# Normalised mix scaled ahead of the output projection, with six output weight buffers

**Profile.** How to read it: one execution, slowest core, us unless ns; L and a number is a source line. 1 busy time by engine, 2 the same in 40 slices (tenths; PEclk the granted TensorE clock), 3 DMA queues, 4 the chain that set the end, 5 groups by cost and what they waited for, 6 DMA issues and landing times.

```text
span 2238.0 us, 39932 instructions; the slowest of 8 cores (2215.1 to 2238.0 us)
## 1 busy us (share of the span) xinstructions
PE 2090.6 (93%) x13518; PEld 1240.4 (55%) x13665; DVE 969.3 (43%) x2123; ACT 821.0 (37%) x1481; POOL 405.6 (18%) x512
## 2 busy tenths in 40 slices
PE   5799999989999998785999998899999999999999
PEld 4344444444656665332444445677776666666666
DVE  3344443431267787685777764533333333100000
ACT  3455555433555555463777763311111111000000
POOL 1000000001034444574222223411110000000000
PEclk9999999999999999897999999999999999999999
DMA  9744434336478998588778765997786542345541
GB/s 190 186 128 132 119 112 123 103 87 125 84 114 138 156 147 146 105 183 161 123 134 145 133 113 123 205 163 133 133 144 116 102 76 39 101 118 133 138 120 49
DMA packets 119606, 284.15 MB, mean 127 GB/s; under 512 B 16368, under 2 KB 54640, under 8 KB 112752
## 3 DMA queue, kind: packets, MB, share of 16 engines
q0 software_dynamic: 43296, 160.45, 42.1%
q1 hardware_dynamic: 76112, 121.14, 20.4%
HBM read 398.44 MB, written 43.53 MB: 197 GB/s over the span
## 4 chain that ended last, share of the span: by engine, by line
PE 81%; DMA 9%; DVE 4%; issue 3%; ACT 2%; POOL 1%; another core or an unknown queue 0%; DVEq 0%; SPq 0%; ACTq 0%; POOLq 0%
PE bk L1567 10%; PE pS L1555 10%; PE bk L783 10%; PE pS L778 9%; PE pS L1585 8%; PE bk L925 8%; PE bk L1585 7%; PE bk L898 5%; DMA reg<-w_outc 4%; PE pS L791 2%; PE pS L811 2%; DMA reg<-x_ctx 2%; PE bk L915 1%; PE bk L719 1%; PE bk L838 1%
## 5 line engine op out<-in xcount | busy, mean ns | idle before, releaser
L1567 PE MATMUL bk<-hown,big 128*128 128x288 bf16 (+1 forms) x1664 | 244.8, 300 | 0.5 <-DMA big<-w_upc 0.5
L1555 PE MATMUL pS<-hown,big 128*128 128x288 bf16 (+1 forms) x1648 | 241.3, 300 | 1.5 <-ACT hown L1593 0.6
L778 PE MATMUL pS<-mix,reg 128*128 128x512 bf16 x953 | 220.8, 381 | 6.3 <-DVE reg L1144 4.9
L783 PE MATMUL bk<-reg,mix 128*128 128x512 bf16 x999 | 223.9, 380 | 1.3
L1555 PEld LDWEIGHTS pS<-hown,big 128*128 128x128 bf16 x1664 | 162.7, 98 | 65.8 <-issue 0.9
L1567 PEld LDWEIGHTS bk<-hown,big 128*128 128x128 bf16 x1664 | 162.8, 98 | 65.7 <-issue 0.8
L1609 ACT ACTIVATE big<-big 128x288 f32<-128x288 f32 (+1 forms) x104 | 49.0, 472 | 398.1 <-DVE big L1652 390.6
L925 PE MATMUL bk<-hown 128*128 128x512 bf16 x730 | 185.5, 381 | 1.0 <-issue 0.2
L1088 ACT ACTIVATE reg<-bk 128x512 bf16<-128x512 f32 (+3 forms) x209 | 104.1, 498 | 221.1 <-PE bk L838 191.8
L1585 PE MATMUL pS<-reg,mix 128*128 128x288 bf16 x1408 | 175.1, 286 | 0.0
L1070 ACT ACTIVATE reg<-pS 128x1024 bf16<-128x1024 f32 (+3 forms) x209 | 171.4, 821 | 6.3 <-PE pS L814 4.9
(11 more groups left out here) (167 smaller groups left out, 2848.9 us busy)
## 6 DMA issues: line engine op xcount, KB each, us to landing
reg<-x_ctx SPq DMA_DIRECT2D x30, 1024.0 KB, 6.2
big<-w_gatec POOLq DMA_DIRECT2D x44, 512.0 KB, 6.2
big<-w_upc POOLq DMA_DIRECT2D x44, 512.0 KB, 8.4
mix<-w_downc POOLq DMA_DIRECT2D x16, 1408.0 KB, 11.2
reg<-w_inc POOLq DMA_DIRECT2D x36, 512.0 KB, 12.1
reg<-w_outc POOLq DMA_DIRECT2D x32, 512.0 KB, 8.9
hown<-w_upc POOLq DMA_DIRECT2D x28, 512.0 KB, 6.9
reg<-k_keep SPq DMA_DIRECT2D x48, 256.0 KB, 6.3
```

Source lines behind the costliest of these rows:

```text
L778: ins = pe.matmul(out[:, :w_], lhsT=wk[a][:, k, :], rhs=hT[t % 2][:, k, :w_] if t < 8 else hown[:, k, 1040:1104], start=k == 0, stop=k == 15)
L783: ins = pe.matmul(out[:R, :], lhsT=lhs, rhs=wv[half][:, k, :], start=k == 0, stop=k == 15)
L1555: ins = pe.matmul(pA[k % 2][:, :n], lhsT=wg[f % 3][:, kc, :], rhs=rhs, start=kc == 0, stop=kc == 15)
L1567: ins = pe.matmul(pC[k % 2][:, :n], lhsT=wu[f % 3][:, kc, :], rhs=rhs, start=kc == 0, stop=kc == 15)
```

**Old kernel.**

| what | value |
|---|---|
| time, median of 3 runs | 2241.72 us (2239.58 to 2243.57) |
| profiled execution: its time / span of its slowest core | 2239.53 us / 2238.0 us |
| spans of the 8 cores | 2215.1 to 2238.0 us |
| mean granted clock of the cores | 0.983 to 0.988 |
| TensorE busy | 2090.6 us (93%) |
| VectorE, ScalarE, GpSimd busy | 969.3 (43%), 821.0 (37%), 405.6 us (18%) |
| 32 loads of an output weight block, 512 KB each | median 8.9 us from issue to landing |

**Task.**

```python
def hybrid_layer(x, k_past, v_past, conv_past, g_norm1, w_in, ..., g_attn_out, g_conv_out, w_out, g_norm2, w_gate, w_up, w_down):
    hn = rmsnorm(x, g_norm1)
    proj = hn @ w_in                       # q, k, v (8 heads x 128) and gb, gc, hc (1024 channels)
    ...                                    # q and k are normalised, cached rows are put ahead
    o_attn = stick_breaking_blocks(q, k_all, v_all, P).reshape(B, T, ATTN_W)
    u = gc * hc
    conv = (conv_w[0] * padded[:, 0:T] + conv_w[1] * padded[:, 1:T + 1] + conv_w[2] * padded[:, 2:T + 2])
    o_conv = gb * conv
    mix = jnp.concatenate([rmsnorm(o_attn, g_attn_out), rmsnorm(o_conv, g_conv_out)], axis=-1)
    x = x + mix @ w_out                    # D_MODEL = 2048
    h2 = rmsnorm(x, g_norm2)
    x = x + (jax.nn.silu(h2 @ w_gate) * (h2 @ w_up)) @ w_down      # D_FF = 5632
```

**Change tried.** The 16 channel blocks of `mix` for the first 512 frames are multiplied in place by the norm factors, on VectorE, four per iteration (`scale`). An output block then is one group of 16 matmuls (`op`) into one accumulator, and one addition of the residual rows on VectorE (`add_rows`), in place of two products and two GpSimd additions. The output weights have six buffers in this stage; the first three and the first four residual blocks are asked for in iteration `NEAR + 3`. The last three convolution groups (one piece of work) come behind the first two roots. Gate and up loads are split in two, and the first three weight blocks of the rear are asked for during the gate blocks.

```diff
-        groups = [("conv", i) for i in range(72)] + [("root", 0), ("root", 1)]
-        for mo in range(16):
-            groups += [("oc", mo), ("oa", mo)]
+        groups = [("conv", i) for i in range(69)] + [("root", 0), ("root", 1)] + [("conv", i) for i in range(69, 72)]
+        groups += [("op", mo) for mo in range(16)]
...
+        wo_slot = [i % 6 if i < 16 else 3 + (i - 16) % 3 for i in range(32)]
...
-        MID = NEAR + 7
+        stops = [(NEAR - 1, gi["conv", 65] + 1), (NEAR + 8, conv_end), (NU + 3, gi["gate", F1 - 3])]
...
-                b, g1 = (MID, 72) if it < MID else (NU + 3, left[0])
+                b, g1 = next(s for s in stops if it < s[0])
...
-                        part_at[0] = at_g[c_near] + 3
+                        part_at[0] = at_g[c_near] + 2
...
                     if kind == "root" and i == 1:
-                        part_at[2] = max(it + 1, at_g[23] + 3)
+                        scale_at = it + 2
+                        soon[gi["op", 0]] = scale_at + 3
...
-                    if kind == "oa" and i == 15:
-                        soon[gi["gate", 0]] = it + 3
-                        part_at[3] = it + 4
+                    if kind == "op" and i == 15:
+                        soon[gi["gate", 0]] = it + 2
+                        part_at[3] = it + 2
...
-        wo = [regf[:, 24576 + i * 2048:26624 + i * 2048].rearrange("p (k n) -> p k n", n=128) for i in range(3)]
+        wo = [regf[:, b:b + 2048].rearrange("p (k n) -> p k n", n=128) for b in (0, 2048, 8192, 24576, 26624, 28672)]
...
                 if mo < 4:
-                    sp.wait_ge(s_G, 72)
+                    sp.wait_ge(s_O, unit_at[None, 2, 0] + 1)
...
-                if it == when["conv", 71] + 1:
+                if it == NEAR + 3:
                     for mo in range(4):
                         load_x(mo)
...
             def load_wo(i):
                 if i < 3:
-                    pool.wait_ge(s_G, 72)
+                    pool.wait_ge(s_O, unit_at[None, 2, 0] + 1)
+                elif i < 6:
+                    pool.wait_ge(s_G, conv_end)
                 else:
-                    pool.wait_ge(s_G, gi["oa", i - 3] + 1)
-                pool.dma_start(out=wo[i % 3], in_=d["w_outc"][i % 16]).then_inc(s_wo[i % 3], 16)
+                    pool.wait_ge(s_G, gi["op", i - 6 if i < 16 else 15] + 1)
+                pool.dma_start(out=wo[wo_slot[i]], in_=d["w_outc"][i % 16]).then_inc(s_wo[wo_slot[i]], 16)
...
-            def add_c(mo):
...
-            def add_a(mo):
...
-                if it == when["conv", 71] + 1:
+                if it == NEAR + 3:
                     for i in range(3):
                         load_wo(i)
-                for i in range(3, 19):
-                    if it == when["oa", i - 3] + 1:
+                if it == when["conv", 71] + 1:
+                    for i in range(3, 6):
                         load_wo(i)
-                if it == when["oa", 10] + 1:
-                    for f in range(2):
-                        load_gate(f)
-                        load_up(f)
+                for i in range(6, 16):
+                    if it == when["op", i - 6] + 1:
+                        load_wo(i)
+                if it == when["op", 12] + 1:
+                    load_gate(0)
+                    load_up(0)
+                if it == when["op", 14] + 1:
+                    load_gate(1)
+                    load_up(1)
                     load_gate(2)
+                for i in range(16, 19):
+                    if it == when["gate", i - 10] + 1:
+                        load_wo(i)
...
-                        kk = 8 + m if kind == "oc" else m
-                        ins = pe.matmul(out[:, :], lhsT=wo[i % 3][:, kk, :], rhs=mix[:, kk, 0:512], start=m == 0, stop=m == 7)
+                    elif kind == "op":
+                        kk = (8 + m) % 16
+                        if m == 0:
+                            pe.wait_ge(s_wo[wo_slot[i]], 16 * wo_turn[i])
+                        if i == 0 and m % 8 == 0:
+                            pe.wait_ge(s_sc, m + 8)
+                        ins = pe.matmul(out[:, :], lhsT=wo[wo_slot[i]][:, kk, :], rhs=mix[:, kk, 0:512], start=m == 0, stop=m == 15)
...
-            def add_conv_half(mo):
...
-            def add_attn_half(mo):
...
+            def scale(kk):
+                if kk == 8:
                     dve.wait_ge(s_rt, 1)
+                if kk == 0:
                     dve.wait_ge(s_rt, 2)
+                    dve.wait_ge(s_oc, seqs.index((7, 0)) + 1)
+                dve.tensor_tensor(out=mix[:, kk, 0:512], in0=mix[:, kk, 0:512], in1=(cacc if kk >= 8 else oacc)[:, 0:512],
+                                  op=ALU.mult).then_inc(s_sc, 1)
+
+            def add_rows(mo):
+                dve.wait_ge(s_xn[mo % 4], 16 * (mo // 4 + 1))
+                dve.wait_ge(s_G, gi["op", mo] + 1)
+                dve.tensor_tensor(out=xn[mo % 4], in0=pX[gi["op", mo] % 2][:, :], in1=xn[mo % 4], op=ALU.add).then_inc(s_xa, 1)
...
+                for k in range(16):
+                    if it == scale_at + k // 4:
+                        scale((8 + k) % 16)
```

More of the change, by code:

```diff
@@ L292, in stage_all @@
         order = (1, 2, 0)
[L293 to L300, removed]
+        wl = [(g, k3) for g in range(8) for k3 in range(3)]
+        wl_of = {(c, k3): 3 * g + k3 for c, (g, ti) in enumerate(work) for k3 in range(3)}
         wl_last = {i: max(3 * c + k3 for (c, k3), j in wl_of.items() if j == i) for i in range(len(wl))}
         c_near = work.index((7, 1))
-        groups = [("conv", i) for i in range(72)] + [("root", 0), ("root", 1)]
-        for mo in range(16):
-            groups += [("oc", mo), ("oa", mo)]
+        groups = [("conv", i) for i in range(69)] + [("root", 0), ("root", 1)] + [("conv", i) for i in range(69, 72)]
+        groups += [("op", mo) for mo in range(16)]
         groups += [("root", 2), ("root", 3), ("gate", 0), ("root", 4), ("up", 0)]
@@ L312, in stage_all @@
         gi = {g: i for i, g in enumerate(groups)}
+        conv_end = gi["conv", 71] + 1
+        wl_end = {i: gi["conv", wl_last[i]] + 1 for i in range(len(wl))}
+        wo_slot = [i % 6 if i < 16 else 3 + (i - 16) % 3 for i in range(32)]
+        wo_turn = [wo_slot[:i + 1].count(wo_slot[i]) for i in range(32)]
         root_cols = [(0, 512), (0, 512), (512, 288), (800, 288), (0, 512), (512, 288), (800, 288)]
@@ L318, in group_size @@
             kind, i = g
-            return {"conv": 16, "root": 2, "oc": 8, "oa": 8, "gate": 16, "up": 16}[kind]
+            return {"conv": 16, "root": 2, "op": 16, "gate": 16, "up": 16}[kind]
         def group_cost(g):
@@ L360, in stage_all @@
                     if kind == "root" and i == 1:
-                        part_at[2] = max(it + 1, at_g[23] + 3)
+                        scale_at = it + 2
+                        soon[gi["op", 0]] = scale_at + 3
+                    if kind == "conv" and i == 71:
+                        part_at[2] = at_g[23] + 3
                         soon[gi["root", 2]] = part_at[2] + 1
@@ L389, in stage_all @@
         s_out = sem("cvo"); s_hi = sem("hi"); s_M = sem("M"); s_lr = sem("lr"); s_rt = sem("rt"); s_qF = sem("qF"); s_ds = sem("dsc")
-        s_wo = [sem(f"wo{i}") for i in range(3)]; s_xn = [sem(f"xn{i}") for i in range(4)]; s_xs = [sem(f"xs{i}") for i in range(4)]
+        s_wo = [sem(f"wo{i}") for i in range(6)]; s_xn = [sem(f"xn{i}") for i in range(4)]; s_xs = [sem(f"xs{i}") for i in range(4)]
         s_wg = [sem(f"wg{i}") for i in range(3)]; s_wu = [sem(f"wu{i}") for i in range(3)]
-        s_vc = sem("vc"); s_ua = sem("ua"); s_xv = sem("xv"); s_xa = sem("xa"); s_hb = sem("hb"); s_x2 = sem("x2"); s_xx = sem("xx")
+        s_sc = sem("sc"); s_xa = sem("xa"); s_hb = sem("hb"); s_x2 = sem("x2"); s_xx = sem("xx")
         s_tg = sem("tg"); s_nx = sem("nx"); s_ne = sem("ne"); s_nl = sem("nl"); s_sg = sem("sg"); s_ts = sem("ts"); s_su = sem("su"); s_at = sem("at")
@@ L411, in stage_all @@
         wun = [hownr[:, 12288 + i * 2048:14336 + i * 2048].rearrange("p (k n) -> p k n", n=128) for i in range(2)]
-        lnr = hownr[:, 16384:17408].bitcast(F32)
-        tgn, sun, sgn, sqn, xacc, rb0, uan = (big[:, b:b + 1024].bitcast(F32) for b in (8704, 9728, 15872, 16896, 17920, 18944, 19968))
-        nxn = uan
+        lnr = [big[:, 9728:10752].bitcast(F32), hownr[:, 16384:17408].bitcast(F32)]
+        tgn, sun, sgn, sqn, xacc, rb0, nxn = (big[:, b:b + 1024].bitcast(F32) for b in (8704, 9728, 15872, 16896, 17920, 18944, 19968))
         aT0 = regf[:, 0:22528].rearrange("p (f t) -> p f t", t=512)
@@ L525, in m_sp @@
                 for mo in range(16):
-                    if it == when["oa", mo] + 2:
+                    if it == when["op", mo] + 1:
                         sp.wait_ge(s_xa, mo + 1)
@@ L568, in load_w @@
                 if i >= 6:
-                    pool.wait_ge(s_G, wl_last[i - 6] + 1)
+                    pool.wait_ge(s_G, wl_end[i - 6])
                 if i % 6 < 4:
@@ L577, in load_wo @@
```

(46 more changed lines are left out.)

34 lines of the change are left out of this document (4 added, 30 removed).

**After the run.** The edit saved 1.1% of the run time.

The changed kernel takes 0.9886 times the time of the kernel before (95% interval 0.9865 to 0.9906). On the 2242.64 us of the kernel before that is about 2217 us, 25.5 us less.

The account below looks back on a forecast made before the run. TensorE was taken as the limit where attention's second query half runs with projection matmuls, with 47 us of excess idling. Weights 25, additions 11 and clock 8, less scalings 8, gave 36 us: 2206 us, range 2188 to 2226.

Parts of the forecast that it names:

- the wait for the weights: Output projection during attention's second query half: nearly all of TensorE's 25.2 us wait for output weights comes back, 25 us.
- the clock: Same stretch, 850 to 1050 us: less idling keeps TensorE's clock up, regaining 8 of about 15 us lost.
- the dropped additions: Output blocks: dropping 32 GpSimd adds, about 55 us, and one of two hops regains 11 us of excess.
- three buffers that are refilled late and the burst: Output weights arrive 11.33 and 32.80 us after request: late buffer refills, and second request behind five gate and up blocks.
- the scalings: Before the first output block: 16 VectorE scalings, 11 us at 0.69 us each, charged as 8 us lost.
- The way to a slower kernel: Row addition stalls VectorE some 2 us per block, scaling gap costs 15 us: about 2252 us; chance of slower 0.07.

**Why the prediction was right, and where its terms were off.**

**The main cause of the gain is the delivery of the output weights, and most of that is one thing: a burst of five gate and up blocks was asked for ahead of the next output weights.** In the kernel before, TensorE waited 10.3 to 17.5 us on every core for the one weight block behind this burst, 14.4 us in the mean. With nothing changed but the burst, whose loads were issued two and four output blocks later, that wait fell to 0.9 us in the mean and the kernel took 2226.4 us, 15 us less (ratio 0.9934). The whole change took it from 2242.6 to about 2217 us, 25.5 us less (ratio 0.9886). With all of the new delivery (six weight buffers, early first loads, the burst split, three blocks of the rear moved out) and nothing else, the kernel took 2220.7 us, which is 18 of the 25.5 us by its ratio, 0.9920. The changed kernel with the old delivery took 2236.3 us, against 2236.4 to 2243.8 us of the kernel before on that chip. The direction and the place of the gain were predicted, and the time lies in the range of 2188 to 2226 us. The likeliest time, 2206 us, was 11 us too low: about 36 us were forecast and 25.5 came. Two of the four terms were too large, the wait for the weights and the clock, and one, the dropped additions, was probably too small.

**The wait for weights.** The prediction took all 25.2 us that TensorE of the slowest core waited for output weights. The wait did go on every core. But the 25.2 us were those of the core that waited longest; the eight cores waited 10.8 to 25.2 us, 19.2 in the mean, and once they were cured another core was the slowest. And not all of a cured wait comes back. With the new delivery alone TensorE's waits as a whole fell by 13.7 us in the mean of the cores (122.9 to 109.2), as those for GpSimd, for attention's values and for VectorE grew by some 5 us together. This is the term that was mis-sized most in what it was to bring: 25 us predicted, about 14 measured.

**The clock.** The prediction took another 8 us for the clock that had been low around these waits. The clock granted between 950 and 1050 us did rise, from between 0.88 and 0.91 to between 0.95 and 1.00. But TensorE's busy time over the same 13665 matmuls fell by only 2.0 us with the new delivery alone (2098.0 to 2096.0 us, mean of the cores) and by 5.4 us with the whole change (2092.6 us). The prediction charged the loss to all of the engine's busy time in the stretch. In the trace much of the low clock lies where the engine had nothing to do: from 1006 to 1040 us, the wait behind the burst on the slowest core, the granted clock was 0.71 and TensorE was busy for 12 of 34 us.

**Why the weights were late.** The prediction named three buffers that are refilled late and the burst side by side. The runs part them. With the burst split alone the wait behind it all but went, and the wait ahead of the first output block stayed (3.7 us in the mean of the cores before, 3.9 us then). The further buffers and the early first loads took away this one and the few microseconds between, and the first output block started 2.9 us earlier. In the time this is 3 us by the ratios and by the mean spans (2214.6 against 2211.8 us); the intervals of the two ratios (0.9911 to 0.9956, 0.9902 to 0.9937) overlap.

**The additions and products taken out.** The prediction took 11 us for 32 GpSimd additions and one hop less behind each block, and took off 8 us for the scalings, 3 us net. On top of the new delivery the rest of the change is worth about 8 us: 0.9920 to 0.9886 in the ratio, where the two intervals just overlap (0.9902 to 0.9937, 0.9865 to 0.9906), and 7.5 us in the mean span. The output stretch (from the first to the last start of the output projection's matmuls for the first 512 frames) is 10.4 us shorter (113.3 to 102.9 us), of which 2.6 are given back by a later first block and a slower stretch behind. So this part was probably sized too low. Its working was also off: the prediction multiplied one addition of 1.73 us by 32, 55 us, but the additions took 1.54 and 1.37 us in the mean, 47 us together. With the old delivery, which also fetches the residual rows late, the same part brought 1 to 4 us. The Trainium skill's "SBUF — State Buffer", section "SBUF: two separate sides", says that VectorE and GpSimd lock each other out of a shared port pair, for VectorE operations with two SBUF inputs against a GpSimd operation that reads SBUF. The trace agrees: with 32 idle additions on GpSimd put back, attention's operations on SBUF data went from 425 to 691 ns and from 696 to 960 ns, while the row addition, with one input in PSUM, stayed at 687 ns. In time these additions cost 2 to 7 us, which is not clear of the noise.

**The scalings.** Charged at 8 us. With 14 of the 16 left out the kernel took 2204.6 to 2211.5 us, about 6 us less than the changed one by the ratios and 7.8 us less in the mean span, so this term held as far as the noise lets one see.

**The way to a slower kernel.** It said that VectorE might wait for the residual rows and hold attention. The mechanism is real, and the sum of the prediction left it out: in the changed kernel VectorE waits 11.8 us for rows in the mean of the cores. With the old delivery it waits 31.2 us in the mean, and TensorE then waits for VectorE up to 17.7 us at a time; that this took the gain away is likely and was not tested alone. With six row buffers in place of four the wait went and the output stretch fell by another 7.5 us, to 95.4 us. But the time stayed (2217.3 and 2220.6 us), as three of the cores then waited 5.8 to 9.0 us for attention's values, asked for late behind a row store in SyncE's queue. So the rows are not worth the 11 us that were missing; taken alone, their wait is worth nothing that these runs can measure. The 2252 us that were named for this way do not follow from its own terms either: with the weight wait won, 2 us lost at each of 16 blocks and 15 us at the scalings, 2242 - 25 + 32 + 15 gives 2264 us.

**What stays open.** Whether the idle additions cost anything in the time isn't settled. Not tried were the changed kernel with only the burst put back, the old weight delivery with early residual rows, and the late convolution groups by themselves.

**What to carry to other kernels.**

Before adding buffers, look at what stands in the same queue ahead of the transfer that is waited for: one prefetch burst asked for some blocks too early cost 15 us, and with its loads issued two and four blocks later the wait of 14.4 us behind it fell to 0.9 us. Look at each wait by itself, too: the one ahead of the first block had another cause, late first loads, and stayed. Take a wait from all cores and not from the slowest: when the metric is the slowest of eight, curing its longest wait hands the metric to the next one. Take the price of a low clock from the busy time of the engine: here the lowest clock, 0.71 for 34 us, fell on 12 us of work. Before an addition that waits for a transfer is moved to an engine that the main loop needs, make sure that the transfer is early, as that engine passes each delay on.

**What the runs showed of the hardware that was not expected.**

- GpSimd additions that nobody waits for lengthen VectorE's operations on SBUF data by 27 to 63 per cent (794 to 1011, 696 to 960, 425 to 691 ns), and leave a VectorE operation with one PSUM input as it was (687 and 687 ns).
- A load of 512 KB behind five others in the same queue took 32.80 us to land, from 1006 to 1040 us with a DMA share of 1.0, against a median of 10.1 us in that stretch.
- The granted clock rose from about 0.89 to 0.95 or more in the stretch of the waits, and TensorE's busy time over the same matmuls fell by 5.4 us of 2098: on the slowest core it had been lowest, 0.71, in 34 us in which the engine was busy for 12.
- SyncE's queue passed a delay on to a transfer of another stage: it waited for a row store of 8.88 us before it asked for attention's values, which then took 19.15 us to land, and TensorE waited 9.0 us for them.
